# A mixer layer on eight cores: the conv groups of the first two blocks in another order, one of them moved in between the gating groups

**Profile.** How to read it: one execution, slowest core, us unless ns; L and a number is a source line. 1 busy time by engine, 2 the same in 40 slices (tenths; PEclk the granted TensorE clock), 3 DMA queues, 4 the chain that set the end, 5 groups by cost and what they waited for, 6 DMA issues and landing times.

```text
span 327.7 us, 5983 instructions; the slowest of 8 cores (324.3 to 327.7 us)
## 1 busy us (share of the span) xinstructions
PE 291.6 (89%) x1795; PEld 150.4 (46%) x1795; DVE 210.3 (64%) x404; ACT 122.2 (37%) x219; POOL 119.8 (37%) x175
## 2 busy tenths in 40 slices
PE   0267999999796999999999999999999999999960
PEld 0144445544342444444455454446555557776520
DVE  3283545568994654528978748668864666657984
ACT  3362444474324223305453145634116342242221
POOL 7873490063651352902325334222432112221311
PEclk9999999999998999999999999999999999999996
DMA  6999999999999970899145634213390102618333
GB/s 169 322 185 167 171 168 165 156 172 157 199 215 170 176 152 14 140 227 282 76 102 156 158 132 145 75 64 95 100 231 26 32 2 89 168 51 208 100 128 128
DMA packets 24435, 46.50 MB, mean 142 GB/s; under 512 B 11090, under 2 KB 11474, under 8 KB 23892
## 3 DMA queue, kind: packets, MB, share of 16 engines
q0 software_dynamic: 8064, 21.24, 36.1%
q1 hardware_dynamic: 16340, 24.89, 27.7%
HBM read 50.76 MB, written 8.85 MB: 182 GB/s over the span
## 4 chain that ended last, share of the span: by engine, by line
PE 51%; DVE 15%; DMA 15%; issue 9%; POOL 4%; ACT 2%; DVEq 1%; SPq 1%; POOLq 0%; ACTq 0%
PE pb L456 26%; DMA wada<-wsc_l 8%; PE pb L465 6%; PE pb L471 6%; PE pb L506 5%; DVE tmp L935 5%; PE pb L507 5%; DMA xc<-x_p 5%; DVE ob L1035 2%; PE pb L542 1%; POOL xa L1213 1%; DVE st L961 1%; DMA xa<-x_s 1%; PE pb L490 1%; DVE ob L1013 1%
## 5 line engine op out<-in xcount | busy, mean ns | idle before, releaser
L456 PE MATMUL pb<-hT,win_bf 128*128 128x512 bf16 (+3 forms) x720 | 131.0, 340 | 0.0
L456 PEld LDWEIGHTS pb<-hT,win_bf 128*128 128x128 bf16 x720 | 70.2, 98 | 57.1 <-issue 2.9
L506 PE MATMUL pb<-wout_bf,yT 128*128 128x512 bf16 (+1 forms) x128 | 48.7, 380 | 2.0 <-POOL yT L1263 1.2
L507 PE MATMUL pb<-wout_bf,yT 128*128 128x512 bf16 (+1 forms) x128 | 48.5, 379 | 0.0
L1257 POOL TENSOR_TENSOR yT<-tmp,tmp 128x512 bf16<-128x512 f32 (+3 forms) x20 | 23.8, 1191 | 56.5 <-DVE tmp L948 46.4
L1263 POOL TENSOR_TENSOR yT<-tmp,tmp 128x512 bf16<-128x512 f32 (+3 forms) x20 | 22.3, 1116 | 50.8 <-DVE tmp L988 31.7
L935 DVE SCALAR_TENSOR_TENSOR tmp<-spad,pv,tmp 128x512 f32<-128x512 f32 (+2 forms) x40 | 29.4, 736 | 16.2 <-ACT tmp L689 9.6
L471 PE MATMUL pb<-wv_bf,hT 128*128 128x512 bf16 (+1 forms) x136 | 30.5, 380 | 2.1 <-DVE tmp L948 2.1
L739 ACT ACTIVATE junk<-ob 128x1024 bf16<-128x1024 f32 (+1 forms) x16 | 16.9, 1053 | 38.8 <-DVE ob L1021 38.8
L710 ACT ACTIVATE tmp<-pb 128x512 f32<-128x512 f32 (+3 forms) x20 | 10.4, 519 | 52.1 <-PE pb L456 51.6
L689 ACT ACTIVATE tmp<-spad,pv 128x512 f32<-128x512 f32 (+2 forms) x20 | 12.7, 636 | 37.5 <-DVE spad L914 20.0
(11 more groups left out here) (126 smaller groups left out, 375.5 us busy)
## 6 DMA issues: line engine op xcount, KB each, us to landing
y_p<-ob SPq DMA_DIRECT2D x15, 512.0 KB, 2.7
xc<-x_p SPq DMA_DIRECT2D x14, 512.0 KB, 8.0
xa<-x_p POOLq DMA_DIRECT2D x10, 512.0 KB, 12.6
win_bf<-win_l POOLq DMA_DIRECT2D x20, 256.0 KB, 20.7
xa<-x_p SPq DMA_DIRECT2D x8, 512.0 KB, 6.2
wada<-wsh_l POOLq DMA_DIRECT2D x8, 256.0 KB, 17.2
wout_bf<-wout_l POOLq DMA_DIRECT2D x2, 1024.0 KB, 22.1
wgate<-wgate_l POOLq DMA_DIRECT2D x2, 1024.0 KB, 32.6
```

The lines of the kernel that those rows point to most:

```text
L456: ins = pe.matmul(bk[:, 0:N[b]], lhsT=wsl(m, k), rhs=hT[b % 2][:, k, 0:N[b]], start=(k == 0), stop=(k == 7))
L506: ins0 = pe.matmul(b0[r, :], lhsT=lhsT, rhs=wout_bf[:, 0, k, :], start=(k == 0), stop=(k == 7))
L507: ins1 = pe.matmul(b1[r, :], lhsT=lhsT, rhs=wout_bf[:, 1, k, :], start=(k == 0), stop=(k == 7))
```

**Old kernel.**

- time, median of 3 runs: 329.01 us (328.71 to 329.27)
- profiled execution, its own time: 329.27 us
- its span on the slowest core: 327.7 us
- TensorE matmul busy: 291.6 us, 89% of the span
- VectorE busy: 210.3 us, 64%
- ScalarE, GpSimd busy: 122.2 us, 119.8 us
- chain that ended last: TensorE 51%, VectorE 15%, DMA 15%, issue 9%

**Computes.**

```python
h = rms_norm(x, g_norm) * (1 + scale) + shift
h_a, b_a, c_a, z_a, u_b, v_b, z_b = split(h @ w_in)
s = c_a * h_a                                   # group A: short gated convolution
y_a = b_a * dwconv3(s) * silu(z_a)
v_n = layer_norm(v_b, g_v, b_v)                 # group B: mixing in chunks of 128 positions
y_b = u_b * (tril(w_s) @ v_n + b_s) * silu(z_b)
y = concat(y_a, y_b) @ w_out
out = rms_norm(x + gate * y, g_final)
```

**Patch.** The order of the first eight conv groups changes. Group (0, 1), kept in SBUF, goes from second to fifth; group (1, 1), also kept in SBUF, goes to the end and is worked on between the gating groups of block 0: its first product after gating group 1, its taps, its product by B and its silu after gating group 2. The v statistics of block 0 and ScalarE's scaling stand after six conv groups instead of seven on VectorE, and the order of the temporary buffers follows. On GpSimd the product of the fourth group comes behind the issue of the loads of `w_out` and of the gate weights.

```diff
-CONV = [(0, 0), (0, 1), (0, 2), (1, 0), (1, 2), (1, 1), (0, 3), (1, 3)]
+CONV = [(0, 0), (0, 2), (1, 0), (1, 2), (0, 1), (0, 3), (1, 3), (1, 1)]
...
@@ scalar_program (tmp_order likewise)
         conv_h(*CONV[0])
-        for n in range(8):
-            if n < 6:
+        for n in range(7):
+            if n < 5:
                 conv_h(*CONV[n + 1])
-            if n == 7:
-                conv_h(*CONV[7])
+            if n == 6:
+                conv_h(*CONV[6])
                 for i in range(4):
                     scale_v(0, i)
             conv_c(*CONV[n])
...
                 silu_g(b, j)
+
+                if b == 0 and j == 1:
+                    conv_h(*CONV[7])
+                if b == 0 and j == 2:
+                    conv_c(*CONV[7])
+                    silu_a(*CONV[7])
@@ vector_program
         conv_s(*CONV[0])
-        for n in range(8):
-            if n < 6:
+        for n in range(7):
+            if n < 5:
                 conv_s(*CONV[n + 1])
-            if n == 7:
+            if n == 6:
                 v_statistics(0, 0, range(4))
-                conv_s(*CONV[7])
+                conv_s(*CONV[6])
             conv_tap(*CONV[n], 1)
             conv_tap(*CONV[n], 0)
             conv_b(*CONV[n])
...
                 gate_u(b, j)
                 mixed(b, j)
+                if b == 0 and j == 1:
+                    conv_s(*CONV[7])
+                if b == 0 and j == 2:
+                    conv_tap(*CONV[7], 1)
+                    conv_tap(*CONV[7], 0)
+                    conv_b(*CONV[7])
@@ gpsimd_program
         y_a(*CONV[2])
-        y_a(*CONV[3])
...
+        y_a(*CONV[3])
         y_a(*CONV[4])
         y_a(*CONV[5])
+        root_v(0, 0)
         y_a(*CONV[6])
-        root_v(0, 0)
-        y_a(*CONV[7])
...
                 y_g(b, j)
+                if b == 0 and j == 2:
+                    y_a(*CONV[7])
```

More of the change, by code:

```diff
@@ L116, in tmp_order @@
     out = [("t1",) + CONV[0]]
-    for n in range(8):
-        if n < 6:
+    for n in range(7):
+        if n < 5:
             out.append(("t1",) + CONV[n + 1])
-        if n == 7:
-            out.append(("t1",) + CONV[n])
+        if n == 6:
+            out.append(("t1",) + CONV[6])
         out += [(kind,) + CONV[n] for kind in ("c1", "c2", "sgA")]
@@ L132, in tmp_order @@
             out += [("sgG", b, j), ("tU", b, j), ("mb", b, j)]
+            if b == 0 and j == 1:
+                out.append(("t1",) + CONV[7])
+            if b == 0 and j == 2:
+                out += [(kind,) + CONV[7] for kind in ("c1", "c2", "sgA")]
     return out
```

**After the run.** Run time went down by 1.3%.

The changed kernel takes 324.23 us (median of 4 runs, 323.70 to 326.11) against 328.86 us for the kernel before beside it. The ratio is 0.9869, 95% interval 0.9838 to 0.9901.

A forecast was written before the change was run, and what follows sets the result against it. VectorE was taken to set the pace from 68 to 104 us. Gains of 3.9 + 0.65, about 4.5 us, with 0.3 us allowed for the moved group, gave 324.8 us, 80% range 323.2 to 327.6.

The forecast's parts named there:

- The stop behind the statistics: TensorE's wait before the bias sums, behind block 0's v statistics: to end about 3.9 us sooner, about one microsecond left.
- the second stop: TensorE's 2.78 us wait before the bias sums, whose bank holds the first value tile until ScalarE has scaled it.
- The first stop: TensorE's 2.15 us wait before the third value tile, for group (1, 2)'s PSUM bank: to go, with that group fourth.
- The clock: Sixteen matmuls after TensorE's wait for the bias sums: 4.97 us against 3.63 us later; half of 1.3 us counted, 0.65.
- The price of the moved group: In block 0's gating groups: 3 to 4 us more on VectorE, pushing block 1's statistics later; 0.3 us allowed.
- the feared stop of 3 to 4 us: Block 1's statistics miss ScalarE's turn at 128.35 us; TensorE stops, falls to the lower clock: 329.5 us, no separate chance.

**Why the prediction was right.**

The main cause: one conv group less of VectorE work stands in front of the v statistics of block 0, and TensorE waited at the end of that chain. Counted from a common event ahead of the change, the first statistic went from 29.43 to 25.52 us, and TensorE was let on to the bias sums at 32.17 instead of 36.08 us: 3.91 us both times, and within 0.05 us of it on every core. The changed kernel took 324.23 us, the kernel before 328.86 us.

- **The stop behind the statistics.** The prediction took the 23.6 us that VectorE needed for six groups, divided by six, and had the second stop end 3.9 us sooner, with about one microsecond left. It ended 3.91 us sooner, with 0.8 to 1.2 us left on seven cores. Taking the mean over the whole stretch was a sound way to a price, since it includes the time lost beside GpSimd (a tap takes 0.75 us in the clear and 1.1 to 1.8 us when it starts while GpSimd works). That it fits to the hundredth is luck: moving the group with the old order kept brought the first statistic 4.1 us forward, and the new order of the others gave 0.2 us of that back. With the new order, putting the group back cost 5.1 us.
- **The first stop.** The prediction had TensorE's earlier stop, 2.15 us for a PSUM bank, go as well, but did not add it to the sum, and rightly. With the new order alone and the group still in front of the statistics, the 2.15 us stop vanished and the second stop grew to 6.0 us; the kernel took 332.62 us, longer than before. With the group moved and the old order kept it took 325.34 us, and its first mixing matmul came 0.33 us later than in the changed kernel. That third of a microsecond is what the new order adds there: it keeps TensorE from being the later one at the bias sums.
- **The clock.** The prediction counted half of 1.3 us, since it could not know whether the shorter stop would spare the lower clock. It did, on all eight cores: sixteen matmuls took 3.61 us. In the profiled execution of the kernel before, only two of eight cores lost the 1.4 us there, and one of them was the slowest. So half was a cautious figure: six cores had nothing to win there, and the slowest one had all of it. Which core falls was chance as far as the runs show, so this term could have come out at nothing.
- **The price of the moved group.** The prediction put the group's cost on VectorE at 3 to 4 us and allowed 0.3 us of it to reach TensorE. On VectorE it was more, 4.8 us of operations in the changed kernel, and TensorE saw less. With that group cut to 16 of 512 positions the kernel took 324.14 us, and the first output matmul came 0.05 us sooner than in the changed kernel. Block 1's statistics did come up to ScalarE's turn (ScalarE waited 0.24 us for them), and no further: the feared stop of 3 to 4 us did not come. Little room was left, though; a longer group there would have held ScalarE up.
- **What followed.** The gain at the first output matmul was 3.9 us in the median of the cores (66.52 against 62.66 us), and at the end of the span 4.3 us (258.45 against 254.19 us); where the 0.4 us between the two come from was not followed up. The span of the slowest core, another core in each execution, went from 327.7 to 322.2 us; the 1.4 us of clock are a part of that. The forecast net gain, 4.5 less 0.3 us, was 4.2 us, and 4.6 us were measured.

That the gain is the group and not the statistics' place was shown as well: with the statistics moved up and all eight groups left in front of the gating groups, TensorE stopped 2.8 to 4.5 us for a bank of the group overtaken, reached the bias sums 3.4 us later than before, and one run took 330.88 us against 328.98 us.

**What to carry to other kernels.**

When an engine stops twice behind the same producer, and the second stop ends at a fixed point of the producer's work, the second stop decides. An earlier buffer that removes only the first one hands its time to the second, and longer waiting may cost the clock as well (here 2.0 us behind the 6.0 us stop). Look for work in front of the deciding result that nothing needs yet and that holds no scarce buffer (here a group kept in SBUF, not in PSUM), and put it where the producer waits for its consumer. Price it by the mean of the whole stretch, interference included, and expect that to be rough: the same group was worth 4.1 us in one order and 5.1 us in the other.

**What the runs showed of the hardware.**

- The same stop on the same kernel does not cost every core its clock. In one execution of the kernel before, six of eight cores stopped 2.8 us ahead of the bias sums, and two of them fell from 2.4 to 1.2 GHz behind it. The other two, cores 1 and 3, had fallen already after the first stop, of 2.15 us; four more cores stopped 2.1 to 2.2 us there and did not fall. On cores 1 and 3 the next sixteen matmuls took 5.3 us instead of 3.6 us, and the 1.7 us were taken back by a shorter second stop (1.1 us). After stops of 0.8 to 1.2 us in the changed kernel no core fell, after the 6.0 us with the group put back all eight did. The kernel before, core 3, and the kernel with the group put back, core 4, which lost most (windows view, columns as above):

```profile
core 3: us, PE busy (x), PEclk, DMA share, GB/s
88.00:96.00 8.00, 6.57 (x23) 0.79 1.06 241
96.00:104.00 8.00, 6.76 (x39) 1.00 0.99 160
```

```profile
core 4: us, PE busy (x), PEclk, DMA share, GB/s
...
104.00:112.00 8.00, 8.00 (x38) 0.65 1.01 172
```

- A VectorE operation of the conv groups with two input tensors in SBUF (from `raw`, `spad` and `tmp`) that starts while a GpSimd product runs waits for its end. On the slowest core of the changed kernel seven of 128x512 do so, and all end 0.55 or 0.56 us after GpSimd's product, however early they started; two of them are 1.71 and 1.64 us long and five are taps of 1.1 to 1.8 us. Some rows of it:

```profile
73.16 1.26 POOL L1273 TENSOR_TENSOR yT<-tmp,tmp 128x512 bf16<-128x512 f32 x1 [2.65 <-DVE tmp L960]
73.27 1.71 DVE L926 SCALAR_TENSOR_TENSOR spad<-raw,beta,tmp 128x512 f32<-128x512 f32 x1 [0.24 <-DVE spad L919]
...
77.49 1.27 POOL L1273 TENSOR_TENSOR yT<-tmp,tmp 128x512 bf16<-128x512 f32 x1 [3.07 <-DVE tmp L958]
77.60 0.69 DVE L924 TENSOR_TENSOR spad<-pb,tmp 128x512 f32<-128x512 f32 x1 [0.24 <-DVE spad L919]
...
80.93 0.75 DVE L926 SCALAR_TENSOR_TENSOR spad<-raw,beta,tmp 128x512 f32<-128x512 f32 x1
```

The first product takes 1.71 us beside GpSimd and 0.75 us where GpSimd starts later; it ends 0.55 us after GpSimd's does. The same step with one input in PSUM (`pb`) takes 0.69 us beside GpSimd as elsewhere. That the operation waits, and does not merely run at half speed, is shown by the kernel with the moved group cut to 16 positions, where one tap takes 0.23 us and the next, started 0.10 us after the start of a GpSimd product, 1.19 us:

```profile
113.54 0.23 DVE L954 SCALAR_TENSOR_TENSOR tmp<-spad,pv,tmp 128x16 f32<-128x16 f32 x1
113.77 1.26 POOL L1288 TENSOR_TENSOR yT<-tmp,tmp 128x512 bf16<-128x512 f32 x1 [1.94 <-DVE tmp L1007]
113.87 1.19 DVE L954 SCALAR_TENSOR_TENSOR tmp<-spad,pv,tmp 128x16 f32<-128x16 f32 x1
```

It ends 0.03 us after GpSimd's product does. The Trainium skill, "SBUF — State Buffer", section "Who interferes with whom", says that a VectorE instruction with two inputs in SBUF contends with a GpSimd instruction that reads SBUF, and that the ports they share are an exclusive lock; the trace agrees, 1.71 against 0.75 us and 1.19 against 0.23 us. With the group put back, the product by B that took 1.51 us was of this kind: it started 0.19 us after the start of a GpSimd operation and ended 0.56 us after its end, and it makes up 0.8 of the 1.2 us by which that order delayed the statistics.
